# A hybrid SSD and gated-DeltaNet block on eight cores: first projections on un-normalised x, normalisation on GpSimd, constants loaded later

## The chip, the cores and the metric

The kernel is one program on all 8 cores of one Trainium2 chip. Every core computes 32 of the 256 output tokens by itself; the cores exchange nothing. The time is the device time of the slowest core in microseconds (us), lower is better.

## The reference

```python
h = concat(meta_tokens, x)                      # 16 + 256 tokens, 2048 wide, float32
n = rms(h) * norm_mix_w
z, xbc, dt, qkv, gate, a, b, merge = split(n @ w_in)
y_gdn = gated_deltanet(conv(q), conv(k), conv(v), g(a), beta(b))   # 16 heads of 128
y_ssd = ssd(conv(xbc), softplus(dt))                               # 32 heads of 64
h += (sig(m0) * (y_ssd @ w_ssd) + sig(m1) * (y_gdn @ w_gdn)) @ w_out
h += peer(rms(h) * norm_ffn_w)                  # product keys, 16 experts of 16384 per head
return rms(h)[:, 16:] * final_norm_w
```

The root mean square of a token is one number per token, so `(x * w * r) @ W` and `((x * w) @ W) * r` are the same, with r taken per token.

## The kernel before

Everything is float32 and lies with features on the 128 partitions and tokens along the columns. A core holds all 272 tokens up to its own (`xT`, 16 blocks of 128 x 272), since the mixers are causal, and its own 32 are the last.

All weight matrices come as one stream of 402 pieces of 512 KB in the order of use (`w_stream`, L407), into a ring of 16 pieces. SP's queue issues them; from the 17th on it waits until TensorE has used the piece that lay there (L406). A piece is two "quarters". The list `QUARTERS`, made by `weave` from plans written by hand, is the order of the stream and of TensorE's projections. A letter W is a quarter of a wide unit (k, v, B, x and "rates", the decay and beta columns; 4 quarters to a unit). It is four items, each a product of one 128 x 128 block with all 272 tokens (`wide_k`, L438 to 455, through `columns`, L428). "1" is one item of such a quarter. N is a quarter of a narrow unit (q, gate, merge, z, C, branches, out, query), which has 16 of them (`narrow`, L476); only the core's own 32 tokens (64 for q and C) are multiplied, with the weights as moving operand. The result must be copied out by ScalarE (L839), turned by TensorE (L502) two quarters later (`TURN_LAG`), and taken in by VectorE.

A start phase comes first: SP loads x in four parts (L400), then all constants in one 1 MB load (L401), then the stream. ScalarE squares x (L854) and multiplies it by the norm's weight, 16 activations (`weigh`, L860). VectorE adds the squares (L1118, L1122), TensorE sums over the partitions with a matrix of ones (L666), ScalarE takes the root (L870), VectorE the reciprocal `x_rn` (L1125) and the product `n_all` (L1130), in four parts that release the four quarters of rates. Then TensorE runs rates, q, k and v of head 0, in this order. ScalarE copies the wide results out of their bank (L833).

From rates come, through VectorE (L1137 to L1170) and ScalarE (L877 to L886, each function with its table load), softplus, its prefix sums per chunk (L1166, semaphore `csum`) and their exponentials (L895, L896). The prefix sums also go to scratch memory (L897, ScalarE's queue) and come back to all partitions through GpSimd's queue (`load_g`, L1655), GpSimd masks them (L1679, L1681), and ScalarE takes the exponentials `E` (L933). TensorE turns five tables of columns (L676) that VectorE copies (L1246).

Then 16 GDN heads follow, `mixer_g` on each engine, of 20 steps. TensorE does one small product per step, and between steps `fill(n)` runs the items that `G_PLAN` gives for step n, projections of the next head's k and v and of a narrow unit; they cover the time in which VectorE, ScalarE and GpSimd turn one small product into the next operand. In head 0 the steps start with K times K transposed (wait for `kn_done`, L1237), then the transposes of X (L532, wait for `x_done`, L1292, which needs `E`), then the products of the inverse's doubling (L435). After these come 4 SSD groups, the branch products, out, query, the routing, and 32 tokens' experts by indirect loads.

What the engines do up to head 0, in the code:

```python
stream(G_STARTS[0] - 4)      # tensor: rates, q, k
for n, (src, key, value) in enumerate(((5, "csum", NC), ...   # columns
stream(G_STARTS[0])          # v
norm_sums(0)
for h in range(GDN_HEADS):
    mixer_g(h)
```

## Time and profile before

| | us |
|---|---|
| median of 3 runs (1095.76 to 1097.87) | 1095.96 |
| the profiled execution | 1096.26 |
| its span, slowest core (core 2; all cores 1087.0 to 1094.4) | 1094.4 |
| TensorE busy | 930.7 |
| VectorE / ScalarE / GpSimd busy | 463.4 / 276.9 / 159.1 |
| read from memory | 285.34 MB |

The span runs from the first to the last instruction of a core, and 1.9 us lie around it. Busy times of different engines overlap. In the rows below, PE is TensorE (PEld its weight loads), DVE VectorE, ACT ScalarE, POOL GpSimd, SP the engine that issues the loads; a "q" behind a name is that engine's sequencer or queue. Behind a row stands how long the engine had been idle and what released it. A matmul of float32 shows as two records for each call.

### The profile page before, as it was taken

The page shows a single profiled execution, that of the slowest core. Times are in us where ns is not written, and L with a number is a line of the kernel's source. Part 1 is how long each engine was busy: PE and PEld are TensorE (multiplying, and loading weights), DVE is VectorE, ACT ScalarE, POOL GpSimd, SP SyncE. Part 2 cuts the span into 40 slices and gives each one's busy share as a digit, 9 for nine tenths or more (in the row PEclk, how much of TensorE's full clock was granted, in tenths as well). Part 3 has the DMA queues.
Part 4 walks back from the last instruction along what each step waited for, and adds up shares of the span by engine and source line. Part 5 has one row for each costly group of instructions (what it writes and reads, how often), then busy time and mean ns, then how long its engine had stood idle before and what let it go on. Part 6 is the DMA issues. An engine that isn't in the chain of part 4 may idle for free.

```text
span 1094.4 us, 28263 instructions; the slowest of 8 cores (1087.0 to 1094.4 us)
## 1 busy us (share of the span) xinstructions
PE 930.7 (85%) x12337; PEld 612.7 (56%) x12337; DVE 463.4 (42%) x1196; ACT 276.9 (25%) x660; POOL 159.1 (15%) x234
## 2 busy tenths in 40 slices
PE   1889999999999999999999999986676647766665
PEld 0557777777777777777666767673345432222221
DVE  5255545554555555555433422230001445534432
ACT  5334334333333333333113202040000101100001
POOL 0021211112222221110100000000000033332310
PEclk9999999999999999999999999996556665555555
DMA  9978777887788778887676799999999989999996
GB/s 290 337 136 230 232 218 207 224 218 209 209 227 232 212 217 227 225 238 211 176 203 173 225 301 318 340 287 343 321 326 338 323 261 340 343 340 333 340 342 235
DMA packets 69658, 287.53 MB, mean 263 GB/s; under 512 B 7968, under 2 KB 8032, under 8 KB 61216
## 3 DMA queue, kind: packets, MB, share of 16 engines
q1 hardware_dynamic: 58896, 214.46, 63.7%
q0 software_dynamic: 10464, 71.05, 21.9%
q8 instruction: 97, 1.59, 0.6%
q14 instruction: 25, 0.20, 0.1%
q10 hardware_dynamic: 176, 0.23, 0.1%
HBM read 285.34 MB, written 0.36 MB: 261 GB/s over the span
## 4 chain that ended last, share of the span: by engine, by line
PE 64%; DMA 28%; DVE 4%; issue 3%; ACT 2%; SPq 0%; POOL 0%; POOLq 0%; ACTq 0%; DVEq 0%
PE ps_low L428 20%; PE ps_high L428 20%; DMA ring<-w_stream 12%; DMA ring<-up,arena 12%; PE ps_low L476 10%; PE ps_high L435 4%; DMA arena<-down,arena 2%; PE ps_low L435 1%; DMA arena<-const 1%; PE ps_high L799 1%; PE ps_low L806 1%; PE ps_low L576 1%; DVE arena L1340 1%; PE ps_low L502 1%; PE ps_low L583 1%
## 5 line engine op out<-in xcount | busy, mean ns | idle before, releaser
L476 PE MATMUL ps_low<-ring,arena 128*32 128x128 f32 (+1 forms) x4416 | 212.8, 320 | 46.4 <-DMA ring<-w_stream 42.5
L428 PE MATMUL ps_high<-arena,ring 128*64 128x272 f32 x1728 | 232.7, 397 | 5.3 <-DVE arena L1130 5.3
L428 PE MATMUL ps_low<-arena,ring 128*64 128x272 f32 x1664 | 213.4, 400 | 0.0
L476 PEld LDWEIGHTS ps_low<-ring,arena 128*32 128x32 f32 (+1 forms) x4416 | 142.7, 124 | 101.6 <-DMA ring<-w_stream 61.5
L428 PEld LDWEIGHTS ps_high<-arena,ring 128*64 128x64 f32 x1728 | 126.5, 138 | 49.8 <-DVE arena L1130 6.1
L428 PEld LDWEIGHTS ps_low<-arena,ring 128*64 128x64 f32 x1664 | 119.7, 139 | 55.3 <-issue 6.7
L1637 DVE SCALAR_TENSOR_TENSOR arena<-arena,ps_high 128x2048 f32<-128x2048 f32 x32 | 73.2, 2288 | 98.8 <-PE ps_high L799 98.8
L806 PE MATMUL ps_low<-ring,arena 128*32 128x512 f32 x256 | 61.9, 1058 | 52.3 <-DMA ring<-up,arena 49.7
L1715 POOL DMA_INDIRECT arena<-down,arena x32 | 30.2, 942 | 440.8 <-DVE arena L1598 354.0
L1178 DVE SCALAR_TENSOR_TENSOR arena<-arena 128x272 f32<-128x272 f32 (+1 forms) x216 | 90.3, 445 | 3.8
L799 PE MATMUL ps_high<-hf_hl,token_of 64*128 64x512 f32 x128 | 66.3, 667 | 8.6 <-DVE arena L1637 8.5
L799 PEld LDWEIGHTS ps_high<-hf_hl,token_of 64*128 64x128 f32 x128 | 36.9, 318 | 65.2 <-issue 34.9
L435 PEld LDWEIGHTS ps_high<-arena 128*64 128x64 f32 x1472 | 62.9, 138 | 18.3 <-issue 5.8
L1095 DVE COPY arena<-ps_low 128x128 f32<-128x128 f32 x32 | 9.3, 292 | 150.5 <-PE ps_low L502 150.3
L435 PE MATMUL ps_high<-arena 128*64 128x64 f32 x1472 | 69.0, 222 | 0.6 <-DVE arena L1314 0.6
L1655 POOL DMA_DIRECT2D arena<-gcs_scratch x16 | 9.3, 580 | 332.7 <-PE ps_high L658 210.5
L806 PEld LDWEIGHTS ps_low<-ring,arena 128*32 128x32 f32 x256 | 7.2, 139 | 76.2 <-issue 60.8
L839 ACT COPY arena<-ps_low 128x128 f32<-128x128 f32 (+1 forms) x37 | 10.0, 270 | 148.7 <-PE ps_low L476 148.7
L1067 ACT ACTIVATE arena<-arena 128x1 f32<-128x1 f32 x32 | 6.5, 203 | 156.8 <-DVE arena L1637 156.8
L1183 DVE TENSOR_SCALAR arena<-arena 128x272 f32<-128x272 f32 (+1 forms) x24 | 9.1, 395 | 83.3 <-ACT arena L833 83.3
L428 PE MATMUL ps_low<-arena 128*64 128x128 f32 (+2 forms) x496 | 35.6, 256 | 4.5 <-DVE arena L1237 4.5
L1233 DVE RECIPROCAL arena<-arena 128x101 f32<-128x101 f32 (+1 forms) x48 | 37.3, 781 | 3.6 <-ACT arena L919 3.0
(265 smaller groups left out, 1011.1 us busy)
## 6 DMA issues: line engine op xcount, KB each, us to landing
ring<-w_stream SPq DMA_DIRECT2D x402, 512.0 KB, 7.8
arena<-gcs_scratch POOLq DMA_DIRECT2D x16, 192.0 KB, 8.4
arena<-xT SPq DMA_DIRECT2D x4, 544.0 KB, 7.6
arena<-const SPq DMA_DIRECT2D x1, 1024.0 KB, 14.6
arena<-gcs_scratch POOLq DMA_DIRECT2D x1, 512.0 KB, 17.4
arena<-down,arena POOLq DMA_INDIRECT x32, 32.3
...
```

Source lines behind the costliest of these rows:

```text
L428: last = mm(out[g, :], lhsT[:, g], rhs, start=start, stop=stop)
L435: last = mm(out[g, :], lhsT, rhs, start=True, stop=True)
L476: last = mm(out[j * width:(j + 1) * width, 0:cols], tokens, ring[:, half % RING, at:at + cols], start=(part == 0), stop=(part == KT - 1))
L502: last = tr(out[:, i * P:(i + 1) * P], sums[:, i * P:(i + 1) * P], ident)
L576: last = tr(m[1][:, c * Q:(c + 1) * Q], vkq[:, c * Q:(c + 1) * Q], ident)
L583: last = mm(m[0][g, at_half(c)], T[:, c, :], ident[:, g], start=True, stop=True)
L799: last = mm(ps_high[:, cols], tokens, hf_hl[0:2 * OWN, cols], start=True, stop=True)
L806: last = mm(ps_low[b * OWN:(b + 1) * OWN, 0:512], up_w[:, t % A_RING, :], up_rows[:, t % U_RING, b * 512:(b + 1) * 512], start=False, stop ...
L1178: V.scalar_tensor_tensor(out=out, in0=raw, scalar=wcol, in1=out, op0=ALU.mult, op1=ALU.add) \
L1233: V.reciprocal(kq_rn[:, cols], kq_rn[:, cols]).then_inc(K["kq_rec"], 1)
L1637: V.scalar_tensor_tensor(out=rows_in, in0=rows_in, scalar=1.0, in1=ps_high[:, :], op0=ALU.mult, op1=ALU.mult, accum_out=acts[:, t:t + 1]). ...
L1715: return pool.indirect_dma_start(out, None, table, bass.IndirectOffsetOnAxis(ap=expert_u[:, t:t + 1], axis=0))
```

## The change

- Rates, k, q and v of head 0 (`FIRST`, in this order now) multiply x that is weighted but not normalised. VectorE multiplies their results by `x_rn` when it takes them out of the bank (`take_first`), ScalarE copies them no more.
- VectorE does the weighting, four products in place; ScalarE's 16 go.
- TensorE does three quarters of rates ahead of the sum of squares.
- GpSimd computes `n_all`, for k of head 1 and all that follows, and takes over the ten clearings and the sum `ident_half` that VectorE did ahead of head 0.
- SP loads the 16 columns of `w_mix` first, then x, two pieces of weights, the rest of the constants in two loads, and the stream.
- q's transposes come one quarter after q, the column transposes after the first quarter of v with a bank each, `norm_sums(0)` one quarter before the end of v; the sigmoid moves behind the other exponentials.
- Head 0 has a plan of its own, with 8 items and one narrow four ahead of its first product.

```diff
           "NNNN", "11", "11", "")
+G_PLAN_FIRST = ("1111NNNN", "1111", "11", "11", "11", "1", "1", "NNNN", "11", "1", "1", "NNNN", "11", "11", "NNNN", "11",
+                "11", "", "11", "11", "")
 G_PLAN_LAST = ("W", "W", "W", "W", "NNNN", "W", "W", "W", "W", "NNNN", "W", "W", "WW", "W", "NNNN", "W", "W", "WW",
...
 
+FIRST = (("rates", 0), ("k", 0), ("q", 0), ("v", 0))
 weave(("WWWW",), unit("rates", 0), [])
-weave(("N" * KT,), [], unit("q", 0))
-weave(("W" * 8,), unit("k", 0) + unit("v", 0), [])
+weave(("WWWW" + "N" * KT + "WWWW",), unit("k", 0) + unit("v", 0), unit("q", 0))
 G_STARTS, S_STARTS = [], []
 
 for _h in range(GDN_HEADS - 1):
...
-        TURN_AT[ENDS[_u] - 1 + (0 if _last else TURN_LAG)] = _u
+        TURN_AT[ENDS[_u] - 1 + (0 if _last else 1 if UNITS[_u] == ("q", 0) else TURN_LAG)] = _u
 WIDTH = {kind: BACK if kind in ("q", "C") else OWN for kind, _ in UNITS}
 
...
         @block.sync
         def _(sp):
+            w_at, w_n = CONST["w_mix"]
+            sp.dma_start(const[:, w_at:w_at + w_n], const_d[:, w_at:w_at + w_n]).then_inc(X_IN[0], 16)
             for part in range(4):
                 ks = slice(part * QT, (part + 1) * QT)
                 sp.dma_start(xT[:, ks, :], xT_d[:, ks, :]).then_inc(X_IN[part], 16)
-            sp.dma_start(const[:, :], const_d).then_inc(K["const_in"], 16)
             for half in range(N_QUARTERS // 2):
+                if half == 2:
+                    for cols in (slice(0, w_at), slice(w_at + w_n, N_CONST)):
+                        sp.dma_start(const[:, cols], const_d[:, cols]).then_inc(K["const_in"], 16)
                 if half >= RING:
 
...
                     if kind == "rates":
+                        pe.wait_ge(K["weighed"], part + 1)
+                    elif (kind, n) == ("k", 1):
                         pe.wait_ge(K["normed"], part + 1)
 
                     pe.wait_ge(W_IN[half % RING], 16 * (half // RING + 1))
                 kk, at = part * QT + k, (q % 2) * QW + k * P
-                last = columns(out[:, 0:L], ring[:, half % RING, at:at + P], n_all[:, kk, :], start=(kk == 0),
...
                 fill(20)
 
 
-            pe.wait_ge(K["const_in"], 16)
+            stream(3)
+            pe.wait_ge(K["const_in"], 32)
             pe.wait_ge(K["sq_added"], 5)
             mm(m[0][:, 0:L], ones, x_sq[:, 0, :], start=True, stop=True).then_inc(K["norm_ss"], 1)
-            stream(G_STARTS[0] - 4)
+            stream(G_STARTS[0] - 3)
 
 
             for n, (src, key, value) in enumerate(((5, "csum", NC), (6, "row_exps", 7), (7, "sp_part", 11),
                                                    (8, "row_exps", 7), (9, "beta_rows", 1))):
                 pe.wait_ge(K[key], value)
-                if n >= 2:
-                    pe.wait_ge(K["colcp"], n - 1)
+                if n == 0:
+                    pe.wait_ge(K["norm_std"], 2)
+                if n == 4:
+                    pe.wait_ge(K["colcp"], 1)
                 for c in range(NC):
-                    last = tr(m[1 + n % 2][:, c * 64:(c + 1) * 64],
+                    last = tr(m[COL_BANK[n]][:, c * 64:(c + 1) * 64],
                               rows[0:64, src, c * Q:(c + 1) * Q], ident[0:64, 0:64])
                 last.then_inc(K["colps"], 1)
-
+            stream(G_STARTS[0] - 1)
+            norm_sums(0)
             stream(G_STARTS[0])
-            norm_sums(0)
             for h in range(GDN_HEADS):
                 mixer_g(h)
 
...
+                if IS_WIDE[u] and UNITS[u] in FIRST:
+                    return
                 act.wait_ge(K["quarter_done"], ENDS[u])
                 if IS_WIDE[u]:
-                    out = {"rates": rates, "v": kv_raw[:, 0, TAPS - 1:], "k": kv_raw[:, 1, TAPS - 1:],
+                    if COUNT[u] == 4:
+                        act.wait_ge(K["wide_in"], 3)
...
                 ks = slice(part * QT, (part + 1) * QT)
                 A(x_sq[:, ks, :], xT[:, ks, :], ACT.Square).then_inc(K["norm_sq"], 1)
-            act.wait_ge(K["const_in"], 16)
-
-            def weigh(part):
-
-                for k in range(part * QT, (part + 1) * QT):
-                    last = A(xT[:, k, :], xT[:, k, :], ACT.Copy, scale=C["w_mix"][:, k:k + 1])
-                last.then_inc(K["weighed"], 1)
+            act.wait_ge(K["const_in"], 32)
 
             A(x_rn[:, 0:1], C["eps"], ACT.Sqrt).then_inc(K["norm_std"], 1)
-
-            act.wait_ge(K["norm_sq"], 4)
-            weigh(0)
-            weigh(1)
             act.wait_ge(K["norm_ss"], 1)
             act.wait_ge(K["norm_std"], 1)
             A(x_rn, m[0][:, 0:L], ACT.Sqrt, bias=C["eps"], scale=1.0 / D_MODEL).then_inc(K["norm_std"], 1)
-            weigh(2)
-            weigh(3)
-            stream(4)
 
 
...
             A(C["alog"][0:64, :], C["alog"][0:64, :], ACT.Exp).then_inc(K["sp_act"], 1)
-            stream(8)
             act.wait_ge(K["sp_part"], 2)
             A(rows[0:64, 4, 0:L], rows[0:64, 3, 0:L], ACT.Ln).then_inc(K["sp_act"], 1)
-            act.wait_ge(K["zeroed"], 1)
-            act.wait_ge(K["wide_in"], 1)
-            A(rows[0:16, 9, PAD:TC], rates[64:80, :], ACT.Sigmoid).then_inc(K["beta_rows"], 1)
-            stream(16)
+            A(EG[:, 0:1], C["eps"], ACT.Exp).then_inc(K["eg_done"], 1)
 
             act.wait_ge(K["csum"], NC)
...
             stream(G_STARTS[0] - 4)
+            act.wait_ge(K["zeroed"], 5)
+            act.wait_ge(K["wide_in"], 1)
+            A(rows[0:16, 9, PAD:TC], rates[64:80, :], ACT.Sigmoid).then_inc(K["beta_rows"], 1)
 
             def activate_kq(h):
...
                 if WIDTH[kind] == OWN:
                     V.tensor_copy(out, turned_of(u).rearrange("p (a b) -> p a b", a=4)).then_inc(K["narrow_in"], 1)
+                elif UNITS[u] in FIRST:
+                    for c in range(2):
+                        V.tensor_tensor(out.rearrange("p (j c) t -> p c j t", c=2)[:, c],
+                                        turned_of(u).rearrange("p (c j t) -> p c j t", c=2, j=2)[:, c, :, BACK - OWN_RAW:],
+                                        bc(x_rn[:, L - OWN_RAW:].unsqueeze(1), [P, 2, OWN_RAW]), ALU.mult) \
+                            .then_inc(K["narrow_in"] if c else K["norm_rec"], 1)
                 else:
 
...
-            for part in range(1, 4):
+            for part in range(4):
+                ks = slice(part * QT, (part + 1) * QT)
                 dve.wait_ge(K["norm_sq"], part + 1)
-                if part > 1:
-                    dve.wait_ge(K["sq_added"], part - 1)
-                V.tensor_tensor(x_sq[:, 0:QT, :], x_sq[:, 0:QT, :], x_sq[:, part * QT:(part + 1) * QT, :], ALU.add) \
-                    .then_inc(K["sq_added"], 1)
+                V.tensor_tensor(xT[:, ks, :], xT[:, ks, :], bc(C["w_mix"][:, ks].unsqueeze(2), [P, QT, L]), ALU.mult) \
+                    .then_inc(K["weighed"], 1)
+                if part:
...
             dve.wait_ge(K["norm_rec"], 1)
-            for part in range(4):
-                ks = slice(part * QT, (part + 1) * QT)
-                dve.wait_ge(K["weighed"], part + 1)
-                V.tensor_tensor(n_all[:, ks, :], xT[:, ks, :], bc(x_rn.unsqueeze(1), [P, QT, L]), ALU.mult) \
-                    .then_inc(K["normed"], 1)
-            stream(4)
-
-
+
+            def take_first(kind, out):
+
+                u = UNIT_NO[kind, 0]
+                dve.wait_ge(K["quarter_done"], ENDS[u])
+                V.tensor_tensor(out, PA[BANK[u]][:, 0:L], x_rn, ALU.mult).then_inc(K["wide_in"], 1)
+
+            take_first("rates", rates)
             sp = K["sp_part"]
             dve.wait_ge(K["wide_in"], 1)
             V.tensor_scalar(rows[0:64, 0, 0:L], rates[0:64, :], C["dtb"][0:64, :], None, ALU.add).then_inc(sp, 1)
-            stream(8)
             dve.wait_ge(K["sp_act"], 2)
             V.tensor_scalar(rows[0:64, 3, 0:L], rows[0:64, 2, 0:L], 1.0, None, ALU.add).then_inc(sp, 1)
...
 
-            stream(G_STARTS[0] - 4)
+            take_first("k", kv_raw[:, 1, TAPS - 1:])
+            dve.wait_ge(K["zeroed"], 5)
+            dve.wait_ge(K["wide_in"], COUNT[UNIT_NO["k", 0]])
+            for tap in range(TAPS):
+                conv_k(0, tap)
+            stream(G_STARTS[0] - 3)
+            dve.wait_ge(K["narrow_in"], COUNT[UNIT_NO["q", 0]])
+            for tap in range(TAPS):
+                conv_q(0, tap)
...
                     .then_inc(K["colcp"], 1)
             dve.wait_ge(K["colps"], 5)
-            V.tensor_copy(col_beta[:, :, :], m[1][:, 0:NC * 64].rearrange("p (c h) -> p c h", h=64)[:, :, 0:16]) \
+            V.tensor_copy(col_beta[:, :, :], m[0][:, 0:NC * 64].rearrange("p (c h) -> p c h", h=64)[:, :, 0:16]) \
                 .then_inc(K["colcp"], 1)
             dve.wait_ge(K["colcp"], 5)
             V.tensor_scalar(col_ngcs[:, :, :], col_gcs[:, :, :], -1.0, None, ALU.mult).then_inc(K["colcp"], 1)
...
-            for tap in range(TAPS):
-                conv_kq(0, tap)
+            take_first("v", kv_raw[:, 0, TAPS - 1:])
             stream(G_STARTS[0])
 
-            dve.wait_ge(K["beta_rows"], 1)
-            V.memset(KN[:, 0, :], 0.0).then_inc(K["zeroed"], 1)
-            V.memset(X[:, 0, 0:PAD], 0.0).then_inc(K["zeroed"], 1)
-            for chunks in (B2T, B4T, B8T, TT):
-                V.memset(chunks[0:HB, :, HB:Q], 0.0).then_inc(K["zeroed"], 1)
-                V.memset(chunks[HB:Q, :, 0:HB], 0.0).then_inc(K["zeroed"], 1)
-            V.tensor_tensor(ident_half, ident[:, 0:HB], ident[:, HB:Q], ALU.add).then_inc(K["zeroed"], 1)
-            dve.wait_ge(K["zeroed"], 16)
+            dve.wait_ge(K["cleared"], 10)
             dve.wait_ge(K["colcp"], 10)
             for part in range(3):
...
+            pool.wait_ge(K["norm_rec"], 1)
+            for part in range(4):
+                ks = slice(part * QT, (part + 1) * QT)
+                G.tensor_tensor(n_all[:, ks, :], xT[:, ks, :], bc(x_rn.unsqueeze(1), [P, QT, L]), ALU.mult) \
+                    .then_inc(K["normed"], 1)
+            G.memset(KN[:, 0, :], 0.0).then_inc(K["cleared"], 1)
+            G.memset(X[:, 0, 0:PAD], 0.0).then_inc(K["cleared"], 1)
+            for g, rest in (HALF, HALF[::-1]):
+                pool.wait_ge(K["normed"], 4)
+                if g is HALF[1]:
+                    pool.wait_ge(K["cleared"], 6)
+                for chunks in (B2T, B4T, B8T, TT):
+                    G.memset(chunks[g, :, rest], 0.0).then_inc(K["cleared"], 1)
+            pool.wait_ge(K["cleared"], 10)
+            pool.wait_ge(K["const_in"], 32)
+            G.tensor_tensor(ident_half, ident[:, 0:HB], ident[:, HB:Q], ALU.add).then_inc(K["cleared"], 1)
```

**Order, TensorE's start.** Before, from the program's beginning to the first quarter of q (L666 is the sum of squares, L428 rates, `normed` the semaphore of `n_all`):

```order
L666 MATMUL ps_low<-arena 128x272 [waits sq_added,const_in]
L428 MATMUL ps_high<-arena,ring 64x272 [waits w_in0,normed]
L428 MATMUL ps_high<-arena,ring 64x272 x7
L428 MATMUL ps_high<-arena,ring 64x272 [waits w_in0,normed]
L428 MATMUL ps_high<-arena,ring 64x272 x7
L428 MATMUL ps_high<-arena,ring 64x272 [waits w_in1,normed]
```

Now, the same place (L438 is rates, L684 the sum of squares):

```order
L438 MATMUL ps_high<-arena,ring 64x272 [waits w_in0,weighed]
L438 MATMUL ps_high<-arena,ring 64x272 x7
L438 MATMUL ps_high<-arena,ring 64x272 [waits w_in0,weighed]
L438 MATMUL ps_high<-arena,ring 64x272 x7
L438 MATMUL ps_high<-arena,ring 64x272 [waits w_in1,weighed]
L438 MATMUL ps_high<-arena,ring 64x272 x7
L684 MATMUL ps_low<-arena 128x272 [waits sq_added,const_in]
L438 MATMUL ps_high<-arena,ring 64x272 [waits w_in1,weighed]
```

Three quarters of rates stand ahead of the sum, and they wait for the weighting and the stream alone.

**Order, TensorE up to the transposes of X in head 0.** Now (L549 is these transposes, L532 before; L493 the narrow quarters of gate):

```order
L438 MATMUL ps_low<-arena,ring 64x272 [waits w_in14,normed,wide_in]
L438 MATMUL ps_low<-arena,ring 64x272 x7
L493 MATMUL ps_low<-ring,arena 32x128 [waits normed,w_in14,narrow_in]
...
L438 MATMUL ps_low<-arena,ring 64x272 [waits w_in0,normed]
L438 MATMUL ps_low<-arena,ring 64x272 x7
L438 MATMUL ps_low<-arena 64x16 [waits kn_done]
...
L438 MATMUL ps_low<-arena,ring 64x272 [waits w_in1,normed]
L438 MATMUL ps_low<-arena,ring 64x272 x3
L549 MATMUL ps_high<-arena 128x128 [waits x_done]
```

Before:

```order
L428 MATMUL ps_low<-arena 64x32 [waits qn_done]
L428 MATMUL ps_low<-arena 64x32
L428 MATMUL ps_low<-arena,ring 64x272 [waits w_in14,wide_in]
L428 MATMUL ps_low<-arena,ring 64x272 x7
L532 MATMUL ps_high<-arena 128x128 [waits x_done]
```

Two quarters and a narrow four now come ahead of the head's first product, and two items in place of four ahead of L549.

**Order, ScalarE between the softplus and head 0.** Before:

```order
L883 ACTIVATE arena<-arena 64x272 [waits sp_part]
L886 ACT_TABLE_LOAD [waits wide_in]
L886 ACTIVATE arena<-arena 16x272 [waits zeroed]
L895 ACT_TABLE_LOAD [waits sp_part]
L895 ACTIVATE arena<-arena 32x128 [waits csum]
```

Now:

```order
L893 ACTIVATE arena<-arena 64x272 [waits sp_part]
L894 ACT_TABLE_LOAD
L894 ACTIVATE arena<-arena 128x1
L902 ACTIVATE arena<-arena 32x128 [waits sp_part,csum]
L902 ACTIVATE arena<-arena 32x128 x5
L903 ACTIVATE arena<-arena 64x384
L904 DMA gcs_scratch<-arena 64x384
L863 COPY arena<-ps_low 128x256 [waits quarter_done]
L908 ACT_TABLE_LOAD [waits wide_in]
```

The sigmoid (L886, now L908) moved behind the exponentials of the prefix sums (L895, now L902), and their table is loaded ahead of the wait for `csum`.

## Rows read from the trace of the kernel before

**Rows 1.** The page: TensorE's busy time and share, and the small transfers' queue.

```profile
PE 930.7 (85%) x12337; PEld 612.7 (56%) x12337; DVE 463.4 (42%) x1196; ACT 276.9 (25%) x660; POOL 159.1 (15%) x234
...
q10 hardware_dynamic: 176, 0.23, 0.1%
```

**Rows 2.** Busy time by stretch: each engine (instructions), PEclk, DMA share, GB/s.

```profile
100.00:560.00 460.00, 456.19 (x7093) 333.97 (x7090) 241.71 (x707) 161.38 (x395) 86.41 (x148) 1.00 0.78 217
...
720.00:800.00 80.00, 56.43 (x1007) 36.70 (x1011) 11.97 (x29) 12.85 (x26) 0.00 (x0) 0.66 1.01 327
```

**Rows 3.** Waits of SP's queue, 600 to 650 us: total, times, longest.

```profile
SPq L406 <- PE ps_low L428: 19.4, 6, 3.7
```

**Rows 4.** Timeline from 0 us: start, duration, engine, line, operands, count, idle, releaser.

```profile
4.90 1.11 ACT L854 ACTIVATE arena<-arena 128x1088 f32<-128x1088 f32 x1 [2.86 <-DMA arena<-xT]
...
17.90 1.25 PE L666 MATMUL ps_low<-arena 128*128 128x272 f32 x2 [17.90 <-DVE arena L1122]
...
21.19 1.85 DVE L1125 RECIPROCAL arena<-arena 128x272 f32<-128x272 f32 x1 [3.44 <-ACT arena L870]
23.08 4.90 DVE L1130 TENSOR_TENSOR arena<-arena 128x1088 f32<-128x1088 f32 x4
...
24.43 9.63 PE L428 MATMUL ps_high<-arena,ring 128*64 128x272 f32 x64 [5.28 <-DVE arena L1130]
```

**Rows 5.** DMA issues of the first 3.34 us: KB each, us to landing.

```profile
arena<-const SPq DMA_DIRECT2D x1, 1024.0 KB, 14.6
ring<-w_stream SPq DMA_DIRECT2D x1, 512.0 KB, 15.3
```

**Rows 6.** Timeline, the rates' chain.

```profile
34.11 0.39 ACT L833 COPY arena<-ps_high 128x272 f32<-128x272 f32 x1 [9.65 <-PE ps_high L428]
...
43.59 1.28 ACT L895 ACT_TABLE_LOAD   x1 [2.92 <-DVE arena L1170]
...
45.74 0.51 ACTq L897 DMA_DIRECT2D gcs_scratch<-arena  x1
...
47.44 0.52 ACT L896 ACTIVATE arena<-arena 64x384 f32<-64x384 f32 x1
```

**Rows 7.** Timeline, from the transposes of q to head 0.

```profile
48.27 0.44 PE L502 MATMUL ps_low<-arena 128*128 128x128 f32 x2 [3.63 <-ACT arena L839]
...
52.55 0.58 POOL L1655 DMA_DIRECT2D arena<-gcs_scratch  x1 [49.91 <-DMA gcs_scratch<-arena]
...
56.29 7.55 PE L428 MATMUL ps_high<-arena,ring 128*64 128x272 f32 x64
...
63.12 0.23 POOL L1681 TENSOR_TENSOR arena<-arena 128x32 f32<-128x32 f32 x1
...
67.42 0.99 ACT L933 ACTIVATE arena<-arena 128x128 f32<-128x128 f32 x3
...
68.85 0.87 PE L428 MATMUL ps_low<-arena 128*64 128x16 f32 x16 [4.50 <-DVE arena L1237]
...
73.20 0.55 PE L532 MATMUL ps_high<-arena 128*128 128x128 f32 x3
```

**Rows 8.** Busy time and granted clock after the second hole.

```profile
69.50:72.20 2.70, 2.70 (x20) 1.48 (x16) 1.12 (x5) 0.00 (x0) 2.21 (x5) 0.53 1.10 230
```

**Rows 9.** GpSimd's masks, line 1679: shortest, median and longest, ns.

```profile
L1679 POOL TENSOR_TENSOR arena<-arena x16: 861/868/1122, 62.3 to 493.2; 128x384 f32<-128x384 f32 x16
```

**Rows 10.** Timeline of VectorE: the second pair of v's taps, heads 0 and 1.

```profile
76.63 1.53 DVE L1178 SCALAR_TENSOR_TENSOR arena<-arena 128x272 f32<-128x272 f32 x2
...
105.83 1.04 DVE L1178 SCALAR_TENSOR_TENSOR arena<-arena 128x272 f32<-128x272 f32 x2
```

**Rows 11.** Timeline: the second block product, VectorE's last copy of it, a narrow four.

```profile
77.40 0.28 PE L435 MATMUL ps_high<-arena 128*64 128x64 f32 x4
...
79.06 0.36 DVE L1316 TENSOR_TENSOR arena<-ps_low,arena 128x192 f32<-128x192 f32 x1
...
96.28 1.08 PE L476 MATMUL ps_low<-ring,arena 128*32 128x128 f32 x32
```

54 lines of the change are left out of this document (36 added, 18 removed).

## The prediction

> **What bounds the kernel now.** I read the page first: TensorE is busy for 85% of the span [rows 1]. Then the busy time by stretch: from 100 to 560 us TensorE is busy for 456 of 460 us while the DMA moves 217 GB/s; from 720 to 800 us it is busy for 56 of 80 us, and the DMA moves 327 GB/s [rows 2]. So the first two thirds are set by TensorE's fixed work, and the rest mostly by the stream of weights. The stream holds 16 pieces of 512 KB and is refilled as TensorE uses them. Between 600 and 650 us the SP queue still waits 19.4 us for TensorE's wide matmuls [rows 3], so it enters the last third full. What TensorE gains before 100 us should reach the end whole.
>
> Next, the timeline of the first 25 us [rows 4]. The projections' first matmul starts at 24.43 us, released by the last step of the norm: squares, column sum, root, reciprocal, product. Until then TensorE does one sum. The first projection's 64 matmul records take 9.63 us; the same 64 take 7.55 from 56.29 [rows 7], 0.115 apart. The 2.1 more are those of a start at half pace for 4.1 us, 18 records long. Then come two holes, 3.63 us before the transposes of q and 4.50 us before head 0 [rows 7]. After the second the granted clock is 0.53 for 2.7 us [rows 8], the 1.2 GHz level, in which 20 records start: 1.4 us are lost. After the first it is the same picture, 3.7 us long.
>
> **The change, term by term** (us of the slowest core's trace; the sum is against 1096.26 us, the profiled execution, 0.3 above the shown median of 1095.96).
>
> *First matmul.* It now needs only x weighted by w_mix, and weight piece 0. Part 0 of x is squared at 6.0, and a VectorE product of 1,088 columns costs 1.23 (four in 4.90) [rows 4], so 7.3. Weight piece 0 was issued at 3.34 and landed 15.3 later, at 18.6; the 1 MB of constants ahead of it had landed at 2.6 + 14.6 = 17.2 [rows 5]. So 512 KB take 1.4 and the constants about 3.0, and without them ahead piece 0 lands at 15.6. A load of 64 bytes a partition now stands ahead of everything, 8 packets on each engine. No row shows such a one; the nearest is the small transfers' queue q10, 176 packets in 0.1% of 16 engines' span, 0.1 each [rows 1]: 0.8, within 0 and 1.2. I take 0.5, as some of it overlaps the start: first matmul at **16.0 instead of 24.43, 8.4 earlier**. The landing of weights, not arithmetic, is its bound.
>
> *Norm.* TensorE does three quarters of rates (48 records: 18 in 4.1, 30 by 0.115, so 7.5) and is at 23.5 past the constants' landing (two more pieces of the stream and 3.0, near 20.5). It sums in 0.6 (1.25 was at half pace [rows 4]): 24.1. The root 0.5 and the reciprocal 1.85 [rows 4] with their gaps: the norm is ready at 26.6, where it was at 23.04. Its scaling of rates in the bank costs VectorE 0.45, so rates stand at 27.1 instead of 34.5 [rows 6]: **7.4 earlier**.
>
> *ScalarE and VectorE.* Sixteen weightings on ScalarE and four normalisations on VectorE (4.9) leave the path. VectorE gains four weightings (4.9), the last at about 16.8, and the square sums after it end near 19.5, before 23.5: hidden by TensorE's three quarters. If piece 0 came much sooner they would not be.
>
> *GpSimd* now normalises x. Its product of 384 columns takes 0.87 [rows 9], hence an estimate of 2.2 for 1,088 (2.5 in full proportion), 8.8 for four, from 26.6 to 35.4. The ten clearings and one sum that it takes over from VectorE follow, about 3 us, to 38.5. The first reader is k of head 1, at 52: hidden by 16 us.
>
> *But GpSimd works beside the rates' VectorE chain*, whose prefix sums ended 9.0 after the rates (34.5 to 43.5) [rows 6]. Beside GpSimd two convolution steps took 1.53, where the same pair of head 1 took 1.04 [rows 10]: 0.25 more each. Eight operations of the chain read two SBUF operands: 2.0. The bounds are 0 (none meet) and 8.8 (the chain stands through all four of GpSimd's). GpSimd's operations are three times as long here as beside that pair, so I take 3.4, above the nearest row. The prefix sums end at 27.1 + 9.0 + 3.4 = 39.5.
>
> The Trainium skill (SBUF — State Buffer, Who interferes with whom) says that a VectorE instruction with two SBUF inputs and a GpSimd one that reads SBUF exclude each other for the whole instruction. Laid out by this rule, with GpSimd's operations at 2.2, the wait is about 4.2 in place of 3.4, and the end 0.8 later; the pair at 1.53 agrees in kind, and its size fits neither better.
>
> *The rows' way to head 0.* Before, scratch was written 2.2 after the prefix sums, 1.28 of it a table load [rows 6] that now lies ahead of them (an exponential on a spare column draws it in): 40.5. It was read 6.8 later (45.74 to 52.55), and the broadcast and GpSimd's masks took until 63.35, 10.8 more [rows 7]: 47.3, 58.1. Both transfers run beside the weight stream as before, so I keep them. Then a table load of 1.28 and three exponentials of 0.99 in all [rows 7], and three products of 0.76: X stands at **61.3**.
>
> *TensorE to that point.* Rates end at 25.9, k (64 records, 7.3) at 33.2, q at 40.1 (64 records of 256 columns in place of 272, 6.9), a quarter of v at 41.9. The stream delivers a piece in 1.6, so q's last piece is there at 37. q's way out waits on ScalarE behind the exponentials: 39.5 + 3.1 [rows 6] + 0.35 = 43.0, a wait of 1.1 that takes the place of the 3.63. The five column transposes, the last behind a sigmoid with its table load, end at 46. Two quarters, the head's norm sum, one quarter: 52. Then k of head 1 (1.8), four narrow (1.0) [rows 11], four more items (1.8), the head's products (0.7), two items (0.9): 58.2. The transposes of X, L532 before, which came at 73.20 [rows 7], must wait for X: **61.3, 11.9 earlier**, with a hole of 3.1 that was not there. What queues behind on TensorE is all of head 0, behind X on GpSimd its B and PP.
>
> *What lies ahead by then.* The change has done six more items (0.46 each) and four narrow ones (1.0): 3.8. But the hole brings back a half-pace stretch, which in the old trace was over by 73.20: 1.8 lost. And head 0's later fills are shorter by as much. The copies after the second block product end 2.0 after TensorE took it up (77.40 to 79.42) [rows 11]; one item in place of three leaves 0.5 uncovered, the next step 0.5 too, and the place that lost its narrow four another 0.5: 1.6 with the small ones.
>
> Sum: 11.9 + 3.8 - 1.8 - 1.6 = **12.3 less**: 1084.0 for such an execution, 1083.7 against the median. The other heads, the later waits' counts and the joined semaphores cost nothing: the same instructions in the same order.
>
> **Rivals.** (A) *No hole at head 0*: GpSimd and the chain hardly meet, X stands at 58, as TensorE arrives, and it keeps full pace: 73.2 - 58.2 + 3.8 - 1.7 = 17.1 less, 1079. For it: ScalarE pauses the chain for 2 us where GpSimd can pass. Against: 8.8 us of GpSimd in a 9 us chain. 0.14.
> (B) *The chain stands aside more, or the scratch lands late*: 8.8 in place of 3.4 is 5.4 later, or the same from two small transfers in a full stream: 4 to 8.5 less, 1090. 0.13.
> (C) *The start isn't carried to the end*, because the last third goes by bytes. For it: 327 GB/s there [rows 2]. Against: the full ring at 600 us [rows 3]. 1095.7. 0.04.
> (D) *Slower: GpSimd's normalisation becomes the gate.* k of head 1, at 52, and everything behind it on TensorE waits for all four products. The hole at X hides 3.1 and 12.3 are to lose, so it decides from 67 on: four operations of over 10 us each where I estimate 2.2. At 12 us each it ends at 75, and the kernel takes 1104. The shape (1,088 columns, one factor repeated over four rows) is in no row; the 384-column one with a repeated factor took 0.87 [rows 9], which speaks against. 0.03.
>
> **How the numbers follow.** The forecast (8.5 to 14 less) has 0.66, A 0.14, B 0.13, C 0.04, D 0.03. The range runs from 1079.5, most of A, to 1091, B whole. About 0.2% (2.2 us) is what a measurement of this kernel tells from no change. Faster: forecast, A and B, 0.93; same: C, 0.04; slower: D, 0.03.
>
> **What the new profile would show.** The first matmul (now L438) near 16.0, released by a DMA; if by VectorE, my bound was wrong. VectorE's reciprocal of 272 columns at 24.7. GpSimd's four products of 2.2 us from 26.6, two-operand VectorE steps beside them drawn out. ScalarE's scratch write at 40.5. A hole of 1 before q's transposes; one of 3 before L549 at 61, released by VectorE's X, and half pace after it. From head 1 on every row as before, 12 earlier. If L549 has no hole, A; if it stands beyond 64, B; if the shift at 600 us is larger than at the end, C; if L438 waits for GpSimd at 52, D. The prediction is wrong if head 1's rows are not about 12 us early.

## The result and the profile after

The changed kernel takes 1090.32 us (median of 6 runs, 1088.57 to 1109.84); the kernel before took 1097.61 beside it. The ratio is 0.9941 [0.9927, 0.9954], so **about 6.5 us less** (5 to 8), where 12.3 were forecast. The profiled execution took 1089.76, against 1096.26 before. Where two cores of one die ran slower, at a lower granted clock (0.826 to 0.831 in e1_gap, e2_turn_later and e6_sixteen), they are left out of the means below, and ratios leave such runs out.

The page, changed kernel (to [rows 1]):

```profile
PE 927.7 (85%) x12337; PEld 611.7 (56%) x12337; DVE 470.3 (43%) x1189; ACT 269.4 (25%) x642; POOL 173.5 (16%) x249
```

TensorE does the same 12,337 instructions. VectorE's 7 more busy microseconds (of two different cores, 3 and 2) are mostly not more work: 6.3 of them are three drawn-out operations, as the timeline will show. Busy time by stretch on core 2 (engines in the order PE, PEld, DVE, ACT, POOL, then PEclk, DMA share, GB/s; to [rows 2, 8]):

```profile
100.00:560.00 460.00, 456.18 (x7079) 333.36 (x7077) 240.86 (x702) 160.71 (x393) 82.50 (x140) 1.00 0.71 216
720.00:800.00 80.00, 55.18 (x934) 33.31 (x937) 8.90 (x25) 7.40 (x15) 0.00 (x0) 0.62 1.00 331
46.90:53.80 6.90, 6.18 (x29) 3.49 (x31) 2.28 (x12) 3.49 (x5) 2.35 (x2) 0.51 1.01 333
64.40:72.00 7.60, 6.52 (x113) 4.40 (x113) 4.70 (x12) 3.16 (x8) 4.55 (x8) 1.00 0.97 204
72.00:80.00 8.00, 5.98 (x116) 4.45 (x117) 3.71 (x12) 1.31 (x5) 1.75 (x3) 1.00 0.97 304
```

The middle of the program is what it was: 456.18 of 460 us. So is the last third, and SP's queue still waits 22.3 us for TensorE between 600 and 650 us (to [rows 3]):

```profile
SPq L416 <- PE ps_high L438: 22.3, 6, 4.9
```

All of the difference lies in the first 100 us. The timeline of the changed kernel's core 2 (start, duration, engine, line, operands, count, idle before and releaser; to [rows 4, 6, 7]):

```profile
14.55 8.18 PE L438 MATMUL ps_high<-arena,ring 128*64 128x272 f32 x48 [14.55 <-DMA ring<-w_stream]
...
25.84 0.44 DVE L1152 TENSOR_TENSOR arena<-ps_high,arena 128x272 f32<-128x272 f32 x1
25.89 10.26 POOL L1686 TENSOR_TENSOR arena<-arena 128x1088 f32<-128x1088 f32 x4 [23.23 <-DVE arena L1145]
26.32 2.27 DVE L1157 TENSOR_SCALAR arena<-arena 64x272 f32<-64x272 f32 x1
...
30.83 0.33 DVE L1159 TENSOR_SCALAR arena<-arena 64x272 f32<-64x272 f32 x1 [2.24 <-ACT arena L890]
...
31.19 2.54 DVE L1161 TENSOR_SCALAR arena<-arena 64x272 f32<-64x272 f32 x1
...
33.77 2.67 DVE L1163 TENSOR_TENSOR arena<-arena 64x272 f32<-64x272 f32 x1
...
36.37 1.84 DVE L1164 RECIPROCAL arena<-arena 64x272 f32<-64x272 f32 x1
...
40.65 1.05 DVE L1184 TENSOR_TENSOR_SCAN arena<-arena 64x128 f32<-64x128 f32 x3
...
42.70 0.51 ACTq L904 DMA_DIRECT2D gcs_scratch<-arena  x1
...
45.22 0.44 PE L519 MATMUL ps_low<-arena 128*128 128x128 f32 x2 [3.77 <-ACT arena L863]
...
50.12 0.64 POOL L1679 DMA_DIRECT2D arena<-gcs_scratch  x1 [11.26 <-DMA gcs_scratch<-arena]
...
60.90 0.24 POOL L1721 TENSOR_TENSOR arena<-arena 128x32 f32<-128x32 f32 x1
...
63.56 0.75 DVE L1316 SCALAR_TENSOR_TENSOR arena<-ps_low,arena 128x16 f32<-128x16 f32 x3 [3.41 <-ACT arena L943]
...
64.36 0.55 PE L549 MATMUL ps_high<-arena 128*128 128x128 f32 x3 [0.86 <-DVE arena L1316]
```

Read from the top. The first matmul starts at 14.55, not at 24.43 [rows 4], and waits for weights alone. The rates are taken out at 25.84. At 25.89 GpSimd begins its four products, and next to them VectorE's short operations become long: L1157 takes 2.27 us, L1161 2.54 and L1163 2.67. Each ends with one of GpSimd's products, which end at 28.46, 33.59 and 36.15 (25.89 and 2.57 apiece): they end at 28.59, 33.73 and 36.44. L1159, of the same shape, starts 0.2 before the second product ends and takes 0.33. The prefix sums end at 41.70, 15.4 behind the rates where it was 9.0. From there on, all is late by as much: scratch 42.70, its read 50.12, X 64.31, and L549 with it.

TensorE's waits before 100 us, changed kernel, core 2 (total, times, longest):

```profile
PE ps_high L438 <- DMA ring<-w_stream: 14.6, 1, 14.6
PE ps_low L519 <- ACT arena L863: 3.8, 1, 3.8
PE ps_low L631 <- issue: 1.4, 1, 1.4
...
PE ps_high L549 <- DVE arena L1316: 0.9, 1, 0.9
PE ps_high L445 <- POOL arena L1737: 0.6, 1, 0.6
PE ps_high L445 <- DVE arena L1345: 0.5, 1, 0.5
...
PE ps_high L445 <- ACT arena L969: 0.4, 1, 0.4
```

Only the first three are large. The third nobody had forecast: "issue" is a stop in which TensorE waits for nothing that the profile shows.

The same moments as means of all eight cores, from the starts of the named instructions (`x_rn` and the sums by their ends), and by how much two heads' outputs and the end moved against the kernel before (minus is earlier). This table is worked out from the traces; the experiments' rows are read with it. Names with the same number in brackets ran on one chip. The first two rows were taken apart from them.

| kernel (chip) | first matmul | x_rn | prefix sums | scratch read | L549 | head 1 | head 15 | end |
|---|---|---|---|---|---|---|---|---|
| before | 24.4 | 23.0 | 43.3 | 52.2 | 73.1 | 0 | 0 | 0 |
| changed | 15.8 | 26.8 | 42.7 | 50.5 | 65.2 | -6.5 | -6.5 | -7.3 |
| e3_old_plan (1) | 16.6 | 27.4 | 43.3 | 51.2 | 66.3 | -5.2 | -5.1 | -1.0 |
| e4_const_first (1) | 19.8 | 31.0 | 46.9 | 54.8 | 69.7 | -3.2 | -2.8 | +1.7 |
| e7_changed (2) | 16.4 | 27.2 | 43.1 | 51.0 | 66.1 | -6.1 | -6.0 | -1.0 |
| e1_again (2) | 16.4 | 27.3 | 36.9 | 44.8 | 59.3 | -11.4 | -11.2 | -6.5 |
| e8_order_only (2) | 27.9 | 26.6 | 47.3 | 56.5 | 76.8 | +3.7 | +3.8 | +7.5 |
| e9_throttle (3) | 15.8 | 27.1 | 43.0 | 49.5 | 64.9 | -9.4 | -9.3 | -9.4 |
| e10_gap_throttle (3) | 16.1 | 26.9 | 36.6 | 44.1 | 58.9 | -14.5 | -14.4 | -14.4 |

A shift, once there, stays from head 1 to head 15 within 0.4 us in every row. The last third does differ from chip to chip (the changed kernel again, e7_changed: -6.0 at head 15 but -1.0 at the end, with a ratio of 0.9935 beside its own kernel before). So I compare stages by the heads, and times by ratios to the kernel before on the same chip.

### The profile page after: what moved, and what is told of

Its sections match the earlier page's. It is cut to its first block, busy times and chain, and to the rows that moved or that the text cites. A ratio compares the mean times of both kernels' runs of the same rounds, so it can differ in the third digit from the quotient of the medians.

```text
span 1088.0 us, 28258 instructions; the slowest of 8 cores (1078.4 to 1088.0 us)
## 1 busy us (share of the span) xinstructions
PE 927.7 (85%) x12337; PEld 611.7 (56%) x12337; DVE 470.3 (43%) x1189; ACT 269.4 (25%) x642; POOL 173.5 (16%) x249
## 4 chain that ended last, share of the span: by engine, by line
PE 62%; DMA 26%; DVE 4%; issue 4%; another core or an unknown queue 2%; ACT 1%; POOL 0%; SPq 0%; POOLq 0%; DVEq 0%; ACTq 0%
PE ps_high L438 19%; PE ps_low L438 19%; DMA ring<-w_stream 13%; DMA ring<-up,arena 11%; PE ps_low L493 10%; PE ps_high L445 4%; PE ps_high L819 2%; PE ps_low L445 1%; DMA arena<-gcs_scratch 1%; PE ps_low L826 1%; PE ps_low L593 1%; DVE arena L1364 1%; PE ps_low L631 1%; PE ps_low L600 1%
## 5 line engine op out<-in xcount | busy, mean ns | idle before, releaser
L493 PE MATMUL ps_low<-ring,arena 128*32 128x128 f32 (+1 forms) x4416 | 210.2, 318 | 51.1 <-DMA ring<-w_stream 45.6
L438 PE MATMUL ps_high<-arena,ring 128*64 128x272 f32 x1728 | 235.1, 399 | 15.8 <-DMA ring<-w_stream 15.8
L438 PE MATMUL ps_low<-arena,ring 128*64 128x272 f32 x1664 | 210.2, 395 | 0.0
L493 PEld LDWEIGHTS ps_low<-ring,arena 128*32 128x32 f32 (+1 forms) x4416 | 143.1, 124 | 104.1 <-DMA ring<-w_stream 64.5
L438 PEld LDWEIGHTS ps_high<-arena,ring 128*64 128x64 f32 x1728 | 127.7, 139 | 60.5 <-DVE arena L1133 15.8
L438 PEld LDWEIGHTS ps_low<-arena,ring 128*64 128x64 f32 x1664 | 118.0, 137 | 54.0 <-issue 4.0
L1196 DVE SCALAR_TENSOR_TENSOR arena<-arena 128x272 f32<-128x272 f32 (+1 forms) x216 | 93.4, 457 | 4.0
L819 PE MATMUL ps_high<-hf_hl,token_of 64*128 64x512 f32 x128 | 66.3, 667 | 10.4 <-DVE arena L1661 10.4
L445 PEld LDWEIGHTS ps_high<-arena 128*64 128x64 f32 x1472 | 63.0, 138 | 20.9 <-issue 6.0
L819 PEld LDWEIGHTS ps_high<-hf_hl,token_of 64*128 64x128 f32 x128 | 36.9, 318 | 67.2 <-DVE arena L1661 30.9
L445 PE MATMUL ps_high<-arena 128*64 128x64 f32 x1472 | 69.5, 224 | 2.1 <-DVE arena L1338 0.6
L438 PE MATMUL ps_high<-arena 128*64 128x128 f32 (+1 forms) x320 | 36.8, 308 | 0.3 <-DVE arena L1389 0.3
```

What stands on the lines that cost most here:

```text
L438: last = mm(out[g, :], lhsT[:, g], rhs, start=start, stop=stop)
L445: last = mm(out[g, :], lhsT, rhs, start=True, stop=True)
L493: last = mm(out[j * width:(j + 1) * width, 0:cols], tokens, ring[:, half % RING, at:at + cols], start=(part == 0), stop=(part == KT - 1))
L819: last = mm(ps_high[:, cols], tokens, hf_hl[0:2 * OWN, cols], start=True, stop=True)
L1196: V.scalar_tensor_tensor(out=out, in0=raw, scalar=wcol, in1=out, op0=ALU.mult, op1=ALU.add) \
```

## The experiments

The theories. **T**: VectorE's rates' chain is kept out by GpSimd for whole instructions, and this sets the sums, scratch and X. **H**: what was lost is TensorE's hole before q's transposes and the 1.2 GHz stretch after it. **P**: the new fill plan of head 0 is given back by short fills. **S**: the start and its load order.

**GpSimd's products out of the chain's way.** The clearings come first, then two products after k's convolution and two after the columns' copies:

```diff
...
+            pool.wait_ge(K["k_tap"], TAPS)
+            normalise(0)
+            normalise(1)
             pool.wait_ge(K["gcs_out"], 16)
             load_g(0)
+            pool.wait_ge(K["colcp"], 10)
+            normalise(2)
+            normalise(3)
...
```

> Only GpSimd's order differs from the changed kernel: clearings first, then two of its four normalisations once VectorE has done the taps of k, the scratch broadcast, and the other two once the column copies are done. Theory L (VectorE's operations stood aside for three whole GpSimd operations, and X of head 0, which TensorE waits for, was late by that): the rates' chain takes 9.0 again, the prefix sums end at 35.7 instead of 42.0, X stands at about 58, the transposes of X at 58 instead of 64.4, and heads 1 to 15 run about 6 us earlier than in the changed kernel, 12 to 13 earlier than before. Rival S (the lateness is in the new TensorE order: shorter fills and lost instruction time): the prefix sums come early, but heads 1 to 15 gain less than 2 us.

The rates' chain in e1_gap, core 1:

```profile
28.91 0.43 DVE L1157 TENSOR_SCALAR arena<-arena 64x272 f32<-64x272 f32 x1
...
31.91 0.30 DVE L1161 TENSOR_SCALAR arena<-arena 64x272 f32<-64x272 f32 x1
32.24 0.44 DVE L1163 TENSOR_TENSOR arena<-arena 64x272 f32<-64x272 f32 x1
...
36.88 1.05 DVE L1184 TENSOR_TENSOR_SCAN arena<-arena 64x128 f32<-64x128 f32 x3
...
40.49 5.05 POOL L1697 TENSOR_TENSOR arena<-arena 128x1088 f32<-128x1088 f32 x2 [9.45 <-DVE arena L1196]
...
59.82 0.55 PE L549 MATMUL ps_high<-arena 128*128 128x128 f32 x3
```

The same three operations take 0.43, 0.30 and 0.44, and the sums end 9.0 behind the rates, as in the kernel before. Only the place of GpSimd's work differs. Over six cores head 1 stands 11.1 ahead. The same kernel ran again for its time, beside the changed kernel:

> The kernel of e1 again, for its time, since half of its first runs were disturbed. In its undisturbed cores heads 1 to 15 stood 10.9 us earlier than before, 4.4 earlier than in the changed kernel. If the start is carried to the end: a ratio to the kernel before of 0.990 +- 0.001. If only the changed kernel's 6.5 are carried: 0.994.

> The changed kernel on the same chip as the other runs of this call, so that their stages can be compared with it: heads 1 to 15 6.5 us earlier than before, ratio 0.994.

e1_again has the ratio 0.9888 [0.9869, 0.9908], e7_changed 0.9935 [0.9919, 0.9952], and the heads stand 11.4 and 6.1 ahead: the overlap costs 5.3 us of the time. The sums and the scratch read come 6.2 earlier, L549 6.8. That is less than I had expected (L549 at 58, it is 59.3; the heads 12 to 13 ahead): only three cores of e1_again still wait for X at L549, for 0.3 to 0.8, and on the others TensorE's own work sets it. Some 1.5 are given back after L549, where the stop at L631 has grown to between 0.9 and 3.5 us on the eight cores.

**Sixteen short products in place of four long.** The same work on the same engine, in instructions of 272 columns:

```diff
-            for part in range(4):
-                ks = slice(part * QT, (part + 1) * QT)
-                G.tensor_tensor(n_all[:, ks, :], xT[:, ks, :], bc(x_rn.unsqueeze(1), [P, QT, L]), ALU.mult) \
-                    .then_inc(K["normed"], 1)
+            for k in range(KT):
+                last = G.tensor_tensor(n_all[:, k, :], xT[:, k, :], x_rn, ALU.mult)
+                if k % QT == QT - 1:
+                    last.then_inc(K["normed"], 1)
```

> GpSimd normalises in 16 operations of 272 columns in place of 4 of 1,088, from the same point on. Lock theory (an operation of one engine keeps the other out as long as it runs): a VectorE operation waits for at most one short one, 0.7 us, in place of 2.3; about eight to ten of the chain's meet one, and between them GpSimd passes in the pauses: the prefix sums end at 40 to 42 instead of 42.7, no VectorE operation of the chain takes over 1.2. Rival (both slow down side by side in proportion): the single operations stretch by the same factor as before, those of 2.3 to 2.7 us remain.

The chain in e6_sixteen, core 0:

```profile
27.21 13.12 POOL L1685 TENSOR_TENSOR arena<-arena 128x272 f32<-128x272 f32 x16 [24.55 <-DVE arena L1145]
27.63 0.50 DVE L1157 TENSOR_SCALAR arena<-arena 64x272 f32<-64x272 f32 x1
...
31.15 0.76 DVE L1161 TENSOR_SCALAR arena<-arena 64x272 f32<-64x272 f32 x1
...
31.94 0.90 DVE L1163 TENSOR_TENSOR arena<-arena 64x272 f32<-64x272 f32 x1
...
38.87 2.04 DVE L1184 TENSOR_TENSOR_SCAN arena<-arena 64x128 f32<-64x128 f32 x3
```

GpSimd now takes 13.12 in place of 10.26, and yet the chain is faster: the three operations take 0.50 to 0.90, the price of a short GpSimd instruction and not of a long one. More operations pay it, the three scans among them (2.04 for 1.05). The sums come 2.0 earlier than in e7_changed, the heads stand 8.6 ahead on six cores, and the ratio is 0.9922 [0.9903, 0.9942]. What VectorE waits for is the GpSimd instruction under way.

**Theory H: the hole filled.** q's way out, and the column transposes behind it, come two quarters later:

```diff
-        ... else 1 if UNITS[_u] == ("q", 0) else TURN_LAG)] = _u
+        ... else 3 if UNITS[_u] == ("q", 0) else TURN_LAG)] = _u
...
-            stream(G_STARTS[0] - 3)
+            stream(G_STARTS[0] - 1)
...
-            stream(G_STARTS[0] - 1)
+            stream(G_STARTS[0])
             norm_sums(0)
-            stream(G_STARTS[0])
...
-            stream(G_STARTS[0] - 3)
+            stream(G_STARTS[0] - 1)
```

> The transposes of q and of the columns come after the third quarter of v instead of the first, the head's norm sum after v. Theory L (X binds): the 3.8 us hole before q's transposes shrinks below 1, a hole of 6 to 8 us opens before the transposes of X, which stay at 64.4 +- 0.5, and heads 1 to 15 stand where they stood or up to 2 us later (half pace after that hole). Rival H (the 3.8 us hole and the half pace behind it are what was lost): heads 1 to 15 come 3 to 6 us earlier.

TensorE's waits in e2_turn_later, core 0:

```profile
PE ps_high L549 <- DVE arena L1315: 6.5, 1, 6.5
```

The hole of 3.8 before q's transposes is gone, and so is the slow stretch behind it (granted clock 1.00 from 44 to 54 us); a hole of 6.5 stands before L549, with a granted clock of 0.61 from 64 to 70. L549 comes at 65.2 in the mean, as in the changed kernel, and the heads stand 6.1 ahead on six cores, as in e7_changed. H falls: what TensorE gains before X it waits for at X.

**The old fill plan for head 0.** `G_PLAN` is used for all heads.

> Head 0 has the plan of the other heads again, all else as changed. Theory L: the transposes of X stay near 64.4, since X binds; the 3.8 us of work that lay ahead of them comes later, but the waits of head 0's short fills (2.8 us with drains of about 1) are gone: heads 1 to 15 move by -1 to +2 us (plus is later). Rival (the plan of head 0 is worth its 3.8 us whole, as the prediction had it less 1.6): 2 to 3 us later. The stop of 0.3 to 1.9 us at L631 with no releaser: if it belongs to this plan it goes; if it is an instruction fetch that the full stream delays, it stays within head 0.

The heads stand 5.2 ahead, against 6.5 and 6.1 of the changed kernel: the new plan is worth 0.9 to 1.3, where 3.8 less 1.6 had been forecast. Its ratio, 0.9949 [0.9923, 0.9976], can't tell the two apart. TensorE's waits in e3_old_plan, core 2:

```profile
PE ps_low L438 <- DVE arena L1261: 3.0, 1, 3.0
PE ps_low L493 <- issue: 0.9, 1, 0.9
...
PE ps_high L549 <- DVE arena L1316: 0.2, 1, 0.2
```

Without the four narrow items early, TensorE waits 3.0 for the head's norm instead, and only 0.2 for X at L549. None of the changed kernel's three waits at L445 is there. The stop at L631 is not there either, on any core; in its place four of the eight cores stop for 0.6 to 2.3 us with no releaser at L493, earlier in TensorE's program (the 0.9 above). So the stop does not belong to L631.

**The start.** In e4_const_first the constants are loaded ahead of the weights again, in the changed kernel; e8_order_only moves them behind two weight pieces in the kernel before, and does nothing else:

```diff
-                if half == 2:
+                if half == 0:
```

```diff
-            sp.dma_start(const[:, :], const_d).then_inc(K["const_in"], 16)
             for half in range(N_QUARTERS // 2):
+                if half == 2:
+                    sp.dma_start(const[:, :], const_d).then_inc(K["const_in"], 16)
```

> The constants' two loads stand ahead of weight pieces 0 and 1 again. Theory: the first matmul waits for the landing of piece 0, so it starts at 18.9 instead of 15.8, everything up to X is 3.0 later, and heads 1 to 15 come 3.0 later than in the changed kernel. Rival (the start is not on the path, the norm or the constants are): under 1 us later.

> The kernel before with one part of the change alone: the constants' load behind weight pieces 0 and 1. Nothing starts sooner, since rates wait for the norm there; the sum of squares waits for the matrix of ones, which lands some 3 us later, at 20.5 instead of 17.3, and ScalarE's weightings too. All of heads 1 to 15 2 to 4 us later than before, ratio 1.002 to 1.004. Rival (the start of the old kernel is bound by the stream): no change or faster.

TensorE's start in e4_const_first, then in e8_order_only, core 2 of each:

```profile
19.88 8.38 PE L438 MATMUL ps_high<-arena,ring 128*64 128x272 f32 x48 [19.88 <-DMA ring<-w_stream]
```

```profile
20.95 1.28 PE L667 MATMUL ps_low<-arena 128*128 128x272 f32 x2 [20.95 <-DMA arena<-const]
28.07 10.19 PE L429 MATMUL ps_high<-arena,ring 128*64 128x272 f32 x64 [5.84 <-DVE arena L1131]
```

With the constants ahead, the first matmul comes 3.2 to 4.0 later in the mean (19.8 for 15.8 to 16.6), everything up to L549 shifts by 3.6 to 4.5, and the heads lose 2.9 to 3.3: ratio 0.9973 [0.9958, 0.9987]. On the kernel before, the same order does harm: the norm's sum needs the constants, comes at 20.95 instead of 17.90 [rows 4], and the heads are 3.7 later (no ratio; its profiled execution took 1103.56, the kernel before 1102.12 in the median of that chip). The order of loads pays only where the first matmul has stopped needing the norm.

**The weight stream held back.** The stop at L631 lies where the DMA engines are busy for 0.97 of the time (72 to 80 us, above; 0.93 to 0.98 on the eight cores). The kernel before, in the same stretch of its core 2:

```profile
72.00:80.00 8.00, 8.00 (x114) 5.36 (x114) 3.87 (x8) 2.22 (x6) 4.65 (x7) 0.93 0.42 88
```

There TensorE's hole had let the ring fill, and the DMA rested. The stop itself runs from 78.63 to 79.99, and just ahead of it, from 77.50 to 78.38, a packet of 16 KB of the queue of kind "instruction" was under way. That queue in the changed kernel, 77 to 80 us (packets, MB, share of 16 engines' time):

```profile
q8 instruction: 1, 0.02, 1.8%
```

e9_throttle keeps the stream at most 8 pieces ahead of TensorE until piece 44, in the changed kernel; e10_gap_throttle does it on top of e1_gap, e11_before_throttle in the kernel before:

```diff
+                if RING <= half < 44:
+                    sp.wait_ge(K["quarter_done"], 2 * (half - 8) + 2)
                 sp.dma_start(ring[:, half % RING, :], w_d[half]).then_inc(W_IN[half % RING], 16)
```

> The changed kernel, and weight pieces 16 to 43 are asked for only when TensorE has used all but 8 of those before them, in place of 16, so that the stream does not run at full rate between 60 and 90 us. Theory F (the stop of 0.3 to 1.9 us at L631 with no releaser is an instruction fetch held up behind the weight stream): it falls below 0.5 on all cores and heads 1 to 15 come 0.7 to 1.2 us earlier than in the changed kernel. Rival (it is TensorE's own, or lies in the waits): it stays at 1.2 in the mean and the heads stand within 0.3 of the changed kernel's 6.1 to 6.5 ahead of before. A later stop of TensorE on the stream would show 8 pieces to be too few.

> e1 (GpSimd's normalisation in VectorE's pauses) with the same limit on the stream. Theory F: the stop at L631, 1.0 to 3.5 us in e1, falls below 0.5; heads 1 to 15 stand 12.5 to 13.5 us ahead of before, where e1 has 11.3, and the ratio to the kernel before is 0.988 +- 0.001. Rival: no change against e1, or later.

> The kernel before, with the limit of 8 pieces ahead for weight pieces 16 to 43. It has no stop at L631, and TensorE's waits before head 0 are for ScalarE and VectorE. If the limit only repairs what the change brought (a fetch late behind the stream, B of head 0 late behind the scratch trip), heads 1 to 15 stand within 0.5 us of before. If the scratch trip is what the stream delays in any kernel, the broadcast of the rows arrives about 1 us earlier, but head 0 waits for K's norm there, so still within 0.5. Rival (the limit is worth 2 to 3 us in itself): heads 2 to 3 us earlier.

e9_throttle, core 2 (its lines are numbered 2 higher): busy time from 72 to 80 us, then the timeline.

```profile
72.00:80.00 8.00, 7.77 (x163) 5.55 (x163) 4.87 (x17) 1.11 (x4) 0.00 (x0) 1.00 0.65 230
```

```profile
63.72 0.55 PE L551 MATMUL ps_high<-arena 128*128 128x128 f32 x3
...
65.38 0.28 PE L447 MATMUL ps_high<-arena 128*64 128x64 f32 x4
...
76.73 0.45 PE L633 MATMUL ps_low<-arena 128*64 128x64 f32 x8 [0.23 <-DVE arena L1366]
...
77.33 1.08 PE L495 MATMUL ps_low<-ring,arena 128*32 128x128 f32 x32
```

```profile
66.78 0.34 PE L445 MATMUL ps_high<-arena 128*64 128x64 f32 x4 [0.58 <-POOL arena L1737]
...
78.18 0.45 PE L631 MATMUL ps_low<-arena 128*64 128x64 f32 x7 [0.23 <-DVE arena L1364]
79.99 0.22 PE L631 MATMUL ps_low<-arena 128*64 128x64 f32 x1 [1.36 <-issue]
...
80.36 1.08 PE L493 MATMUL ps_low<-ring,arena 128*32 128x128 f32 x32
```

The second fence is the changed kernel at the same places, and the 3.0 us of core 2 come apart by subtraction: 0.64 at L549 (64.36 to 63.72; 0.3 in the mean of the cores), 0.76 more at L445 (1.40 there), 1.58 more across L631 (80.36 to 77.33). The stop is gone on all eight cores. The wait of 0.58 at L445 went with it: the scratch trip takes 5.5 instead of 6.8 in the mean, and the read behind it reaches the masks after 4.9 instead of 10.2; X no longer waits for the rows, and GpSimd, whose queue holds B behind the read for head 1, gets to B in time. The heads stand 9.4 ahead; ratio 0.9920 [0.9894, 0.9946]. I had put the heads at 0.7 to 1.2 ahead of the changed kernel's, and they are 2.9 ahead.

e10_gap_throttle has the heads 14.5 ahead, where 12.5 to 13.5 had been expected: both gains add up. It takes 1081.02 (1080.75 to 1082.86), **0.9870 [0.9850, 0.9891]**, 14 us less than the kernel before, and is the best version found. e11_before_throttle moves the heads by 0.1, though its scratch read comes 2.7 earlier: in the kernel before neither the rows nor the stream bound anything. It has no ratio; its lowest run is 1100.51, that of the kernel before 1100.77.

## Why the prediction was wrong in size

The direction and the bound on the end were right; the time, 1090.3, lies in the range, at its upper end; the forecast of 12.3 less is almost twice what came. What happened is rival B. Its price, "4 to 8.5 less", holds, and so does the first half of its condition. In part that is luck: the chain stood aside for 6.4 and not 8.8, and the rest came from losses behind X that B did not have. Point by point, on core 2 unless said:

- **First matmul**: forecast 16.0, released by a DMA; 14.55, and 15.8 in the mean, released by the ring's landing. Right. The 3.0 of the constants are e4_const_first's 3.2 to 4.0.
- **Norm**: forecast 26.6; 25.8. Rates taken out at 26.3 for 27.1. Right, 0.8 to the good.
- **GpSimd's products**: estimate 2.2 each; 2.57 beside VectorE's chain, 2.53 where VectorE was mostly idle (5.05 for two in e1_gap). It is the full proportion to the 384-column row, which the prediction had as its upper value.
- **The step that failed: "I take 3.4"** for the chain beside GpSimd. It measured 6.4, all of it in three operations: 2.27, 2.54 and 2.67, where alone they take 0.43, 0.30 and 0.44 (e1_gap; their gaps are the same to 0.1). The fault has two parts. I took the loss per operation from the nearest row, 0.25, which stood beside a GpSimd operation that took 1.12 there (0.87 is the median of its line, so the new ones were 2.3 times as long and not "three times"); the loss is what is left of GpSimd's instruction, so it grows with it. And I counted the operations with two SBUF operands only, while L1157 and L1161 are scalings with one. The other two-operand steps of the chain cost nothing, since GpSimd had ended at 36.15. The Trainium skill (SBUF — State Buffer, Who interferes with whom) says that whichever of the two engines issues first has the shared ports for the whole instruction, and lists tensor_scalar among the operations that can take them; these rows agree. The prediction had quoted the section's part on two inputs and had given it 4.2.
- **The rows' way**: scratch to its read 7.4 on core 2 for 6.8, read to masks 11.0 for 10.8. With the chain's 3.0 and the 0.8 gained it makes X 64.31 for 61.3. The mean gain at L549 is 7.9, against 11.9.
- **q's hole**: forecast 1.1, was 3.77, with half pace behind it (0.51 from 46.9 to 53.8). It came from the same 3.0 and cost nothing (e2_turn_later). The hole at L549 is 0.86 for 3.1, for TensorE arrived late by as much.
- **After X**: forecast +3.8 for the plan, -1.8 for half pace, -1.6 for shorter fills, +0.4 together; measured -1.4 in the mean, from -7.9 at L549 to -6.5. The half pace did not come behind so short a hole (PEclk in the windows from 64.4 and 72). But the fills gave back more: on core 2 the waits at L445 are 0.58, 0.44 and 0.47 with three smaller ones, 2.4 in all, and the kernel before had one of 0.23. And the stop at L631, 0.3 to 1.9 on the eight cores, 1.26 in the mean, had no term at all. Some 1.2 to 1.5 us of core 2's net have no row of their own; I leave them open.
- **Carried to the end**: -6.5 from head 1 to head 15, with SP's queue waiting 22.3 us for TensorE after 600. Right; C is refuted. D too: the last product ended at 36.15, some 20 us before TensorE turned to k of head 1.

So of 5.8 us missing, 4.0 were lost ahead of X and 1.8 behind it. e1_again gives back 5.3 and e9_throttle 3.0 of them. That they come to 8, more than is missing, is mainly because e1_again takes away the whole 6.4 of the chain, of which 3.4 were in the forecast.

What is shown and what is argued: that GpSimd's instruction keeps VectorE out is shown, by place and by length. That the full stream makes the stop at L631 is shown for this kernel, by taking it away. How much of it comes varies: e2_turn_later has it on four cores and e4_const_first on three, and in e10_gap_throttle it is still there on two (1.0 and 0.2), one of which had its DMA engines busy for 0.98 from 64 to 72 us. That the stop is a fetch of instructions that came late behind weights is argued, but the traces hold more for it than the kind of the queue. On the eight cores of the changed kernel's profile and the eight of e1_again's, TensorE stops at the same place of its program, and goes on 1.1 to 1.6 us after the end of the last 16 KB packet of that queue, however long the stop was (0.3 to 3.5); the four stops of e3_old_plan, at another place, end 1.2 to 1.4 after such a packet. In e9_throttle that packet had ended at least 1.9 before TensorE came to the place. No run holds back that packet alone.
